# Root sums of four token blocks moved beside the chunks of a hybrid decoder block on eight cores

## Chip, cores and metric

One Trainium2 chip, all 8 cores. Every core runs the same program on its own part of the input (256 of 2048 tokens are its own); there is no communication between them. The metric is the device time in microseconds of the slowest core.

## What is computed

One layer of a decoder block with three branches, and a final norm, all in float32. The parts that matter here:

```python
h = rms_norm(x, norm_g)                       # every token needs 1 / sqrt(mean(x^2) + eps)
proj = h @ w_in
u_ssm, z_ssm, q, k, v, z_attn, q_mem, z_mem, gate_logits = split(proj)
y = s5_ssm(u_ssm, ...)                        # diagonal complex scan over all 2048 tokens
o_ssm = gelu-and-GLU(y) * silu(z_ssm)
o_attn = three head groups of causal dilated window attention (dilation 1, 4, 16) * silu(z_attn)
kv_mem = rms_norm(mem, mem_norm_g) @ w_mem_kv
o_mem = cross attention of q_mem into the 256 memory tokens * silu(z_mem)
merged = sum over branches of sigmoid(gate) * (o_branch @ w_br)
out = rms_norm(x + merged @ w_out, final_norm_g)
```

The reference holds matrix products in float32, so the kernel multiplies in three passes of split operands: each matrix is cut into a high half (a rounded copy made by ScalarE) and a low half (the rest, made by VectorE), and `three_pass` issues high x high, high x low and low x high. A matrix can be multiplied only when both halves are there.

## The kernel before

**Chunks.** The scan and the widest attention group need projections of all 2048 tokens, so each core makes them for 8 chunks (c = 0 to 7) of 256 tokens. A chunk has 8 slots of one pass of TensorE each: six `u` passes (24 matmuls of 256 columns), kept by VectorE, and two `v` passes (24 of 320 columns), kept by ScalarE (`keep_pass`, one slot later). `SLOTS` is the order of (chunk, slot), s = 8c + slot. Pass p needs that pass p - 4 was kept, since four PSUM banks turn. The results go to DRAM by `store_chunk` and come back later as inputs of the scan.

**Jobs.** `job_step(what, j)` handles block j of 256 tokens: 0 to 7 are the chunks, 8 (`NCORES`) the core's own tokens, 9 and 10 the neighbour's 512 tokens before them, 11 (`JOB_MEM`) the memory tokens. Its steps are `sq` (ScalarE, two squares of 128x1024 with their sums, on tokens that SP loads into `xt`, one buffer), `root` (ScalarE), `recip` (VectorE), `spread` (PE, over all partitions, into PSUM), `keep` (ScalarE, into `rinv`), for j of 8 and more `scale` (VectorE, 8 instructions, on `xb`), and `split` (ScalarE high, VectorE low; `h_ready` counts the low ones). `job_slots(chunk, slot)` says beside which pass each step of each engine stands. Before, block c + 1 goes beside chunk c, all of block 8 and most of 9 beside chunk 7, and blocks 10 and 11 in the beats (`JOB_BEATS`).

**Tables.** Beside the passes the matrices of the scan are made, in 8 units of 6 slots (`S_TAB`, `PER`, `table_slot`): w = 0 `output_rows` (VectorE), 1 `transposable`, the input matrix (VectorE), 2 `angles` (VectorE; SP stores `ca_d`), 3 sines and exponentials (ScalarE, L958 to L972; PE's kernel products), 4 `rotations` (VectorE, L1532 to L1534) and `kpad` (ScalarE), 5 `response` (VectorE) and `m3` (ScalarE), then SP's `m3_d` and eight `toep_d` stores in the next slot. Within a slot each engine first keeps a pass, then does its job steps, then its table step.

**Beats.** After the chunks come beats, each with one pair of weight tiles (`load_pair`, `high`, `low`, two raw buffers, two split ones): beats 0 and 1 are `q`, then `k0`, `v0`, `k1`, `v1` (beats 2 to 5), and so on to 54. Pair `N_STAY` is beat 0's. The raw buffers lie over the tables' `bpar`, `sx`, `cpar` and `ss`, so SP waits for `rot_ready` of unit 8 before it loads the first pair. Beside the beats stand the chunk inputs of the scan (`chunk_inputs(v)`, beats in `V_AT`, from `load_v(v)`), the bias tables (`mirrored`, `bias_turn`) and attention.

**Queues.** Every engine takes its instructions in the order of the program. SP issues all DMAs, one after another, and waits at each for the semaphores ahead of it. Waits are written out by hand.

Of the kernel before, what the change touches and what calls it, by code (L numbers as in the profile page):

```python
# [131 lines left out]
V_AT = (2, 3, 4, 4, 5, 5, 5, 6, 7, 8, 9, 10)  # L132
# [15 lines left out]
def build_program(nc, x_all, x_tok, w_all, w_glu, gains, b_gate, b_glu, ssm_lam, ssm_b, ssm_c, ssm_d, rel_bias, buckets,  # L148
# [54 lines left out]
    rq = put(fixed, "rq", [P, 2])  # L203
    rinv = put(fixed, "rinv", [P, 2, OWN])
# [46 lines left out]
    bk, brow = put(r, "bk", [NBUCKET + 1, 3, 384]), put(r, "brow", [NH, 3, 384])  # L251
# [106 lines left out]
    ev_stored = [sem(f"ev_stored{i}") for i in range(2)]  # L358
# [12 lines left out]
    v_loaded = [sem(f"v_loaded{i}") for i in range(2)]  # L371
    v_mm, v_kept, v_red = sem("v_mm"), sem("v_kept"), sem("v_red")
# [67 lines left out]
    def job_slots(chunk, slot):  # L440

        if chunk < NCORES - 1:
            at = {1: ("split",), 2: ("sq",), 3: ("root",), 5: ("recip",), 7: ("spread",)}
            if chunk == 0:
                at = {6: ("root", "recip"), 7: ("spread",)}
            return ([("keep", chunk)] if chunk and slot == 0 else []) + [(what, chunk + 1) for what in at.get(slot, ())]
        own = {1: ("sq",), 2: ("root",), 3: ("recip",), 4: ("spread",), 5: ("keep", "scale"), 6: ("split",)}
        prev = {4: ("sq",), 5: ("root",), 6: ("recip",), 7: ("spread", "keep")}
        if slot == 0:
            return [("keep", chunk)]  # L450
        return ([(what, NCORES) for what in own.get(slot, ())] + [(what, NCORES + 1) for what in prev.get(slot, ())])

    JOB_BEATS = {0: [("scale", 9), ("sq", 10), ("split", 9)], 1: [("root", 10)],
                 2: [("recip", 10), ("spread", 10)], 3: [("keep", 10), ("scale", 10), ("split", 10), ("sq", 11)],
                 4: [("root", 11)], 5: [("recip", 11), ("spread", 11), ("keep", 11)],
                 6: [("scale", 11), ("split", 11)]}
# [58 lines left out]
    with nc.Block() as block:  # L515
        @block.sync
        def _(sp):
# [94 lines left out]
            def store_chunk(c):  # L612

                sp.wait_ge(p1_cols, kept_count(pass_at(c, KS - 1)))
                done = ev_stored[c % 2]
                for e in range(2):
# [3 lines left out]
                                 ).then_inc(done, 16)  # L620
# [3 lines left out]
                             ev[:, c % 2, at:at + 4 * P].rearrange("p (r c) -> p r c", r=2)).then_inc(done, 16)  # L624
                src = ev[:, c % 2, KS * OWN:KS * OWN + SC]
                src = bass.AP(src.tensor, src.offset, [src.ap[0], [4 * P + SC, 2], [1, SC]])
                sp.dma_start(s_d[2 * c:2 * c + 2].rearrange("r p c -> p r c"), src).then_inc(done, 16)
# [12 lines left out]
            for c, i in SLOTS:  # L640
# [43 lines left out]
            def load_v(v):  # L684
                i = v % 2
                if v == 0:
                    for e in range(2):
                        sp.wait_ge(ev_stored[e], 64 * NCORES // 2)
# [12 lines left out]
                if v >= 2:  # L701
                    sp.wait_ge(v_red, 4 * (v - 1))
                sp.dma_start(v_w[:, i, :, :, :].rearrange("p g a c -> p g (a c)"),
                             rot_d[gs, :, 0:2, :].rearrange("g p a c -> p g (a c)")).then_inc(done, 16)
# [59 lines left out]

            load_mirrored(0)
            for b in range(NB):
# [5 lines left out]
                if b == 1:  # L772
                    load_v(0)
                    load_v(1)
# [3 lines left out]
                if b == 1:  # L778
                    load_tokens(JOB_MEM)
                if b == 4:  # L780
# [53 lines left out]
        def _(act):  # L834
# [22 lines left out]
            def job_step(what, j):  # L857
                x = xb[X_SLOT[j]]
                if what == "sq":
                    act.wait_ge(xt_loaded, 16 * (j + 1))  # L860
                    if j >= 4:

                        act.wait_ge(p1_rows, kept_count(pass_at(min(j - 4, NCORES - 1), N_P1 - 1)))
                        act.wait_ge(x_spread, j - 3)
                    for e in range(2):
                        nc.scalar.activation(xt[:, e, :], xt[:, e, :], ACT.Square,
                                             accum_out=r_tok[:, j % 4, e:e + 1]).then_inc(x_sq, 1)
                if what == "root":
                    act.wait_ge(x_sq, 2 * (j + 1))
                    nc.scalar.activation(r_tok[:, j % 4, :], r_tok[:, j % 4, :], ACT.Sqrt, bias=eps[:, 0:1],  # L870
                                         scale=1.0 / D).then_inc(x_root, 1)
                if what == "keep":
                    act.wait_ge(x_spread, j + 1)
                    if j >= 2:
                        act.wait_ge(p1_cols, kept_count(pass_at(min(j - 2, NCORES - 1), KS - 1)))
# [1645 lines left out]
```

## Time and profile before

| | us |
|---|---|
| median of 2 runs | 770.33 (762.89 to 777.77) |
| profiled execution, its own time | 765.87 |
| its span, core 7 (the slowest) | 764.1, granted clock 0.879 |
| spans of the other cores | 743.9 (core 1, clock 0.931) to 759.7 (core 6, clock 0.882) |
| busy of the span on core 7 | PE 92%, VectorE 58%, ScalarE 51%, GpSimd 7% |

The profile is of one execution; times are from the start of core 7's span. PE is the matmul side of TensorE, PEld its weight load, DVE is VectorE, ACT ScalarE, SPq the queue of SyncE that issues DMAs. The granted clock is the mean TensorE clock as a share of 2.4 GHz. A wait is idle time of an engine just before an instruction, with the instruction or transfer that released it. L numbers are lines of the kernel before. In the views some digits of tile names are left out (`u_d` is printed so, `v2_d` as `v_d`, `m3_d` as `m_d`).

### The profile page before, as it was taken

The page shows a single profiled execution, that of the slowest core. Times are in us where ns is not written, and L with a number is a line of the kernel's source. Part 1 is how long each engine was busy: PE and PEld are TensorE (multiplying, and loading weights), DVE is VectorE, ACT ScalarE, POOL GpSimd, SP SyncE. Part 2 cuts the span into 40 slices and gives each one's busy share as a digit, 9 for nine tenths or more (in the row PEclk, how much of TensorE's full clock was granted, in tenths as well). Part 3 has the DMA queues.
Part 4 walks back from the last instruction along what each step waited for, and adds up shares of the span by engine and source line. Part 5 has one row for each costly group of instructions (what it writes and reads, how often), then busy time and mean ns, then how long its engine had stood idle before and what let it go on. Part 6 is the DMA issues. An engine that isn't in the chain of part 4 may idle for free.

```text
span 764.1 us, 12580 instructions; the slowest of 8 cores (743.9 to 764.1 us)
## 1 busy us (share of the span) xinstructions
PE 704.7 (92%) x5080; PEld 675.9 (88%) x5080; DVE 441.0 (58%) x776; ACT 391.4 (51%) x739; POOL 54.1 (7%) x19
## 2 busy tenths in 40 slices
PE   7988999999999978949899999999899998989996
PEld 7968988999999978939888989898899998989995
DVE  4585957786776362464477642735041346977754
ACT  5767366776678552322365452633023587453342
POOL 1000000000000002402034440000000000000000
PEclk9898899998999978979999998978587898888887
DMA  8989765989878998831846447657472643587631
GB/s 236 299 254 281 216 156 146 241 238 229 208 193 199 284 255 232 257 108 26 253 143 207 159 135 196 180 179 186 132 200 76 184 157 115 193 262 258 225 124 55
DMA packets 123029, 146.64 MB, mean 192 GB/s; under 512 B 35351, under 2 KB 107963, under 8 KB 113244
## 3 DMA queue, kind: packets, MB, share of 16 engines
q1 hardware_dynamic: 122972, 145.85, 66.7%
q8 instruction: 40, 0.66, 0.4%
q14 instruction: 17, 0.14, 0.1%
HBM read 115.10 MB, written 30.73 MB: 191 GB/s over the span
## 4 chain that ended last, share of the span: by engine, by line
PE 62%; DVE 14%; DMA 7%; ACT 7%; issue 4%; SPq 4%; DVEq 0%; ACTq 0%
PE bank L1895 16%; PE bank L1896 16%; PE bank L1897 16%; PE bank L2152 2%; PE bank L2151 2%; ACT rgh L854 2%; PE bank L2117 2%; DMA toep<-toep_d 2%; DMA w_raw<-w_all 2%; DMA q_d<-stage 1%; DVE v_t L1648 1%; SPq L623 1%; DVE t L1653 1%; DMA mirrored<-bias_d 1%; DMA xb<-x_all 1%
## 5 line engine op out<-in xcount | busy, mean ns | idle before, releaser
L1335 DVE TENSOR_TENSOR rgl<-w_raw,rgh 128x2048 fp32r<-128x2048 f32 (+1 forms) x36 | 80.9, 2247 | 104.6 <-ACT rgh L854 104.6
L1895 PE MATMUL bank<-hoh,rgh 128*128 128x256 f32 x416 | 132.3, 318 | 0.0
L1896 PE MATMUL bank<-hol,rgh 128*128 128x256 f32 x416 | 126.1, 303 | 0.0
L1897 PE MATMUL bank<-hoh,rgl 128*128 128x256 f32 x416 | 125.8, 302 | 0.0
L1895 PE MATMUL bank<-h1h,w1h 128*128 128x256 f32 x384 | 114.5, 298 | 6.0 <-DVE w1l L1320 4.1
L1896 PE MATMUL bank<-h1l,w1h 128*128 128x256 f32 x384 | 112.4, 293 | 0.0
L1897 PE MATMUL bank<-h1h,w1l 128*128 128x256 f32 x384 | 112.3, 292 | 0.0
L854 ACT ACTIVATE rgh<-w_raw 128x2048 fp32r<-128x2048 f32 (+1 forms) x47 | 88.3, 1879 | 41.5 <-PE bank L1897 34.0
L1895 PEld LDWEIGHTS bank<-hoh,rgh 128*128 128x128 f32 x416 | 89.4, 215 | 3.2 <-issue 2.4
L1896 PEld LDWEIGHTS bank<-hol,rgh 128*128 128x128 f32 x416 | 89.2, 214 | 2.6 <-issue 2.3
L1897 PEld LDWEIGHTS bank<-hoh,rgl 128*128 128x128 f32 x416 | 88.9, 214 | 0.0
L1895 PEld LDWEIGHTS bank<-h1h,w1h 128*128 128x128 f32 x384 | 78.3, 204 | 8.0 <-DVE h1l L1351 4.2
L1896 PEld LDWEIGHTS bank<-h1l,w1h 128*128 128x128 f32 x384 | 78.5, 204 | 0.0
L1897 PEld LDWEIGHTS bank<-h1h,w1l 128*128 128x128 f32 x384 | 78.4, 204 | 0.0
L830 POOL TENSOR_TENSOR rgl<-w_raw,rgh 128x2048 fp32r<-128x2048 f32 x11 | 50.7, 4610 | 341.9 <-ACT rgh L854 341.9
L1648 DVE TENSOR_TENSOR v_t<-bank,v_w 128x224 f32<-128x224 f32 x96 | 32.6, 381 | 52.5 <-ACT uown L1107 52.5
L1895 PE MATMUL bank<-wvh,h1h 128*128 128x320 f32 x128 | 41.4, 324 | 5.3 <-DVE wvl L1392 4.4
L1896 PE MATMUL bank<-wvl,h1h 128*128 128x320 f32 x128 | 40.8, 319 | 0.0
L1895 PE MATMUL bank<-oh,rgh 128*128 128x256 f32 x128 | 38.7, 302 | 2.2 <-DVE ol L1808 1.6
L1897 PE MATMUL bank<-wvh,h1l 128*128 128x320 f32 x128 | 40.7, 318 | 0.0
L1896 PE MATMUL bank<-ol,rgh 128*128 128x256 f32 x128 | 38.5, 301 | 0.0
L1897 PE MATMUL bank<-oh,rgl 128*128 128x256 f32 x128 | 38.5, 301 | 0.0
(357 smaller groups left out, 1649.5 us busy)
## 6 DMA issues: line engine op xcount, KB each, us to landing
w_raw<-w_all SPq DMA_DIRECT2D x50, 1024.0 KB, 6.3
xb<-x_all SPq DMA_DIRECT2D x13, 1024.0 KB, 8.4
xt<-x_tok SPq DMA_DIRECT2D x12, 1024.0 KB, 9.0
u_d<-ev SPq DMA_DIRECT2D x16, 384.0 KB, 8.7
v_u<-u_d SPq DMA_DIRECT2D x48, 128.0 KB
q_d<-stage SPq DMA_DIRECT2D x8, 512.0 KB, 4.5
qraw<-q_d SPq DMA_DIRECT2D x7, 512.0 KB, 9.6
ca_d<-ca SPq DMA_DIRECT2D x8, 384.0 KB, 6.9
```

The lines of the kernel that those rows point to most:

```text
L623: sp.dma_start(v2_d[2 * c:2 * c + 2].rearrange("r p c -> p r c"), ev[:, c % 2, at:at + 4 * P].rearrange("p (r c) -> p r c", r=2)).then_inc ...
L830: nc.gpsimd.tensor_tensor(lo, w_raw[:, i % 2, :, 0:kt, :], hi.bitcast(F32), ALU.subtract).then_inc(w_lo_pool, 1)
L854: nc.scalar.activation(pair_parts(i)[0][:, :, 0:kt, :], w_raw[:, i % 2, :, 0:kt, :], ACT.Copy).then_inc(w_hi, 1)
L1335: nc.vector.tensor_tensor(lo, w_raw[:, i % 2, :, 0:kt, :], hi.bitcast(F32), ALU.subtract).then_inc(w_lo, 1)
L1648: ins = nc.vector.tensor_tensor(v_t[:, e, 2 * g:2 * g + 2, :, :], val[:, 2 * g:2 * g + 2, :, :], w[:, g, :, :].unsqueeze(2).to_broadcast(( ...
L1653: nc.vector.tensor_reduce(t12[:, e, gs, :, :].rearrange("p g h k -> p (g h) k"), v_t[:, e, :, :, :], AX.X, ALU.add).then_inc(v_red, 1)
L1895: nc.tensor.matmul(out, ah, bh, start=(start and n == 0), stop=False)
L1896: nc.tensor.matmul(out, ah, bl, start=False, stop=False)
L1897: mm = nc.tensor.matmul(out, al, bh, start=False, stop=(stop and n == len(pairs) - 1))
L2117: mm = nc.tensor.matmul(psum[3 + a][:, NC * e:NC * (e + 1)], v_m3[:, i, g, :], v_u[:, i, g, :], start=True, stop=True)
L2151: nc.tensor.matmul(out, ca3[:, g, :], xs[:, TG * o + g, :], start=True, stop=False)
L2152: mm = nc.tensor.matmul(out, toep3[:, g, :], uown[:, TG * o + g, :], start=False, stop=True)
```

## The change

- The tables start one slot later (`S_TAB` 12 to 13).
- `sq`, `root`, `recip`, `spread` and `keep` of blocks 8, 9, 10 and 11 stand beside chunks 3, 4, 5 and 6 (`SIDE_JOB`), each with the next chunk's block: `sq` of the side block in slot 4, both roots in slot 5 (before, the chunk's was in slot 3), both reciprocals in slot 6, both spreads in slot 7. Their sums and spread values get tiles of their own (`r_side`, `rinv_side`, the second half of PSUM bank 4). `xt` is loaded in the order of `NORMS`: two loads beside each of chunks 3 to 5, one beside 6, and none later.
- Block 8 is scaled in slot 6 of chunk 6 and split in slot 3 of chunk 7, block 9 scaled in slot 4 and split in slot 6, block 10 scaled in slot 7 and split in beat 0, block 11 scaled in beat 2 and split in beat 6. The row of `rinv` for attention (`rq_row`) is copied in slot 3 of chunk 6.
- SP: `store_chunk` is cut in two, `store_inputs` (u, one slot sooner) and `store_values`, with semaphores of their own. In chunk 7 the first two weight pairs are loaded in slot 4 (before, 3), with block 10's input behind them; after chunk 7 come `store_inputs(7)`, the third pair, `load_v(0)`, `store_values(7)`, `mirrored`, `load_v(1)`. Block 11's input is loaded at beat 1 (before, 4).
- Chunk inputs of the scan stand one or more beats sooner (`V_AT`), and PE waits only for their `v_u` and `v_m3`, VectorE for `v_w`.
- The high and low pieces of the value weights go two per k at k = 1 to 4 of the first stage, and block 1 is split after that loop.

```diff
-V_AT = (2, 3, 4, 4, 5, 5, 5, 6, 7, 8, 9, 10)
+V_AT = (1, 2, 2, 3, 4, 4, 5, 5, 6, 7, 8, 9)
...
-    S_TAB, PER = 12, 6
-    ALL_TAB = (6, 8, 9, 10, 11)
+    S_TAB, PER = 13, 6
+    ALL_TAB = (6, 8, 9, 11, 12)
+    SIDE_JOB = {3: NCORES, 4: NCORES + 1, 5: NCORES + 2, 6: NCORES + 3}
+    NORMS = [0, 1, 2, 3] + [j for c in range(3, 7) for j in (c + 1, SIDE_JOB[c])]
...
     def job_slots(chunk, slot):
+        if chunk == 0:
+            return {6: [("root", 1), ("recip", 1)], 7: [("spread", 1)]}.get(slot, [])
+        if chunk == NCORES - 1:
+            return {0: [("keep", chunk), ("keep", NORMS[-1])], 3: [("split", NCORES)], 4: [("scale", NCORES + 1)],
+                    6: [("split", NCORES + 1)], 7: [("scale", NCORES + 2)]}.get(slot, [])
+        at = {0: [("keep", chunk)], 1: [("split", chunk + 1)], 2: [("sq", chunk + 1)], 3: [("root", chunk + 1)],
+              5: [("recip", chunk + 1)], 7: [("spread", chunk + 1)]}
+        if chunk in SIDE_JOB:
+            side = SIDE_JOB[chunk]
+            at.update({3: [], 4: [("sq", side)], 5: [("root", chunk + 1), ("root", side)],
+                       6: [("recip", chunk + 1), ("recip", side)], 7: [("spread", chunk + 1), ("spread", side)]})
+        if chunk - 1 in SIDE_JOB:
+            at[0].append(("keep", SIDE_JOB[chunk - 1]))
+        if chunk == NCORES - 2:
+            at[6].append(("scale", NCORES))
+        return at[slot] if slot in at else []
...
+    JOB_BEATS = {0: [("split", NCORES + 2)], 2: [("scale", JOB_MEM)], 6: [("split", JOB_MEM)]}
...
             def load_tokens(j):
-                if j:
-                    sp.wait_ge(x_sq, 2 * j)
+                if norm_at(j):
+                    sp.wait_ge(x_sq, 2 * norm_at(j))
...
+                if i == 0 and c:
+                    store_inputs(c - 1)
                 if i == 1 and c:
-                    store_chunk(c - 1)
+                    store_values(c - 1)
                 table_slot(s)
                 if i == 3 and c < NCORES - 1:
+                    load_tokens(SIDE_JOB[c] if c in SIDE_JOB else c + 2)
+                    load_queries(c + 1)
+                if i == 5 and c in SIDE_JOB and c < NCORES - 2:
                     load_tokens(c + 2)
-                    load_queries(c + 1)
-                if i == 2 and c == NCORES - 1:
-                    load_tokens(NCORES + 1)
-                if i == 5 and c == NCORES - 1:
-                    load_tokens(NCORES + 2)
-                if c == NCORES - 1 and i == 3:
+                if c == NCORES - 1 and i == 4:
                     sp.wait_ge(k_mm, NU)
                     sp.wait_ge(ba_ready, NU)
                     sp.wait_ge(rot_ready, NU)
                     load_pair(N_STAY)
                     load_pair(N_STAY + 1)
+                    load_x(NCORES + 2)
+            store_inputs(NCORES - 1)
             load_pair(N_STAY + 2)
-            load_x(NCORES + 2)
-            store_chunk(NCORES - 1)
...
                 if v == 0:
                     for e in range(2):
-                        sp.wait_ge(ev_stored[e], 64 * NCORES // 2)
+                        sp.wait_ge(u_stored[e], 32 * NCORES // 2)
+                    sp.wait_ge(v_stored[0], 32 * NCORES // 2)
+                    sp.wait_ge(m3_kept, 16 * NU)
+                    sp.wait_ge(rot_kept, 16 * NU)
...
+            load_v(0)
+            store_values(NCORES - 1)
             load_mirrored(0)
+            load_v(1)
...
-                if b == 1:
-                    load_v(0)
-                    load_v(1)
...
-                pe.wait_ge(v_loaded[i], 96 * (v // 2 + 1))
+                pe.wait_ge(v_loaded[i], 80 * (v // 2 + 1))
...
-                else:
-                    pe.wait_ge(x_kept, N_JOB)
```

## Rows read from the trace of the kernel before

**Rows 1.** Chain that ended last, 128 to 275: start us, us, what

```profile
154.90 0.53 PE bank L1911 x4
...
254.01 12.04 DMA w_raw<-w_all
...
272.97 1.24 PE bank L1911 x4
```

**Rows 2.** Busy time by stretch, PE (instructions), PE clock, DMA share, GB/s

```profile
293.40:420.00 126.60, 109.60 (x776) 0.91 0.58 175
128.10:154.90 26.80, 26.80 (x216) 0.95 0.81 198
```

**Rows 3.** Waits of PE, 225 to 400: us in total, times, longest

```profile
PE bank L1895 <- DVE hpl L1351: 11.3, 1, 11.3
PE bank L1911 <- DVE r_tok L1341: 6.7, 1, 6.7
PE bank L2117 <- DMA v_w<-rot_d: 2.8, 1, 2.8
PE bank L2095 <- DMA mirrored<-bias_d: 2.6, 1, 2.6
PE bank L2166 <- ACT rinv L878: 1.4, 1, 1.4
```

**Rows 4.** The same view as rows 2, just behind the 11.3 us

```profile
336.00:340.00 4.00, 3.39 (x16) 0.50 0.78 262
```

**Rows 5.** Timeline of DVE, chunk 3, and unit 6: start us, us, what [idle before]

```profile
133.52 1.04 DVE L1305 TENSOR_TENSOR ca<-pw_sar,cpar 128x864 f32<-128x864 f32 x1
...
137.09 2.29 DVE L1351 TENSOR_TENSOR h1l<-xb,h1h 128x2048 fp32r<-128x2048 f32 x1
...
142.49 1.28 DVE L1400 TENSOR_TENSOR wvl<-qraw,wvh 128x512 fp32r<-128x512 f32 x2
...
146.45 0.39 DVE L1411 TENSOR_SCALAR sx<-sx 128x432 f32<-128x432 f32 x1
...
152.38 0.20 DVE L1532 TENSOR_TENSOR w_sl<-sm,sc 128x42 f32<-128x42 f32 x1 [4.88 <-ACT rot L972]
...
153.86 0.15 DVE L1341 RECIPROCAL r_tok<-r_tok 128x2 f32<-128x2 f32 x1
...
233.58 0.20 DVE L1532 TENSOR_TENSOR w_sl<-sm,sc 128x42 f32<-128x42 f32 x1 [4.88 <-ACT rot L972]
```

**Rows 6.** Timeline of ACT, chunk 3

```profile
137.96 1.08 ACT L866 ACTIVATE xt<-xt 128x1024 f32<-128x1024 f32 x1
...
146.87 0.56 ACT L958 ACTIVATE ss<-sx 128x432 f32<-128x432 f32 x1 [3.80 <-DVE sx L1411]
...
147.91 1.28 ACT L961 ACT_TABLE_LOAD   x1
...
152.25 1.72 ACT L981 ACTIVATE kpad<-bank 16x128 f32<-16x128 f32 x6
```

**Rows 7.** Timeline of SP's DMA queue, chunk 3, and chunk 7 beside the weights

```profile
134.99 6.72 SPq L587 DMA_DIRECT2D toep_d<-kpad  x8
...
142.23 1.06 SPq L618 DMA_DIRECT2D u_d<-ev  x2
...
146.61 0.59 SPq L537 DMA_DIRECT2D xt<-x_tok  x1
...
256.58 12.55 SPq L587 DMA_DIRECT2D toep_d<-kpad  x8
```

**Rows 8.** Landing: of the xt loads, 100 to 370, and of u_d (KB, median us)

```profile
DMA to landing us min/median/max: 6.1/8.8/10.9
...
u_d<-ev SPq DMA_DIRECT2D x12, 384.0 KB, 8.7
```

**Rows 9.** Timeline of DVE, last rotations, and the scale of block 8

```profile
251.59 0.36 DVE L1534 TENSOR_TENSOR rot<-sm,ss 128x192 f32<-128x192 f32 x1
...
264.20 3.25 DVE L1346 SCALAR_TENSOR_TENSOR xb<-xb,g_in,rinv 128x256 f32<-128x256 f32 x8 [8.11 <-ACT rinv L878]
```

More of the change, by code:

```diff
@@ L203, in build_program @@
     rq = put(fixed, "rq", [P, 2])
+    r_side = put(fixed, "r_side", [P, 4, 2])
     rinv = put(fixed, "rinv", [P, 2, OWN])
@@ L250, in build_program @@
     qraw = put(list(r), "qraw", [P, KD, 2, 2, 2 * 16])
-    bk, brow = put(r, "bk", [NBUCKET + 1, 3, 384]), put(r, "brow", [NH, 3, 384])
+    bk = put(r, "bk", [NBUCKET + 1, 3, 384])
+    brow, rinv_side = put(list(r), "brow", [NH, 3, 384]), put(list(r), "rinv_side", [P, 4, OWN])
     wa_r = [w1_r[0], w1_r[0] + 16 * 1024]
@@ L357, in build_program @@
     rq_row_kept, rq_mm, rq_kept = sem("rq_row_kept"), sem("rq_mm"), sem("rq_kept")
-    ev_stored = [sem(f"ev_stored{i}") for i in range(2)]
+    u_stored = [sem(f"u_stored{i}") for i in range(2)]
+    v_stored = [sem(f"v_stored{i}") for i in range(2)]
     m_mm, m_ev = sem("m_mm"), sem("m_ev")
@@ L371, in build_program @@
     v_loaded = [sem(f"v_loaded{i}") for i in range(2)]
+    vw_loaded = [sem(f"vw_loaded{i}") for i in range(2)]
     v_mm, v_kept, v_red = sem("v_mm"), sem("v_kept"), sem("v_red")
@@ L440, in job_slots @@
     def job_slots(chunk, slot):
[L442 to L456, printed above, removed]
+        if chunk == 0:
+            return {6: [("root", 1), ("recip", 1)], 7: [("spread", 1)]}.get(slot, [])
@@ new lines, in job_slots, with norm_at, root_of, rinv_of @@
+        if chunk - 1 in SIDE_JOB:
[3 more added lines that the diff above has]
+        return at[slot] if slot in at else []
+    def norm_at(j):
+        return NORMS.index(j)
+    def root_of(j):
+        return r_tok[:, j % 4, :] if j < NCORES else r_side[:, j - NCORES, :]
+    def rinv_of(j):
+        return rinv[:, j % 2, :] if j < NCORES else rinv_side[:, j - NCORES, :]
+    def spread_of(j):
+        return psum[4][:, 0:OWN] if j < NCORES else psum[4][:, OWN:2 * OWN]
@@ L619, in store_chunk, with store_values @@
                                  ev[:, c % 2, 0:KS * OWN].rearrange("p (n c) -> p n c", n=KS)[:, :, NJ * e:NJ * (e + 1)]
-                                 ).then_inc(done, 16)
+                                 ).then_inc(u_stored[c % 2], 16)
+            def store_values(c):
                 sp.wait_ge(p1_rows, kept_count(pass_at(c, N_P1 - 1)))
@@ L703, in load_v @@
                 sp.dma_start(v_w[:, i, :, :, :].rearrange("p g a c -> p g (a c)"),
[L704 removed]
+                             rot_d[gs, :, 0:2, :].rearrange("g p a c -> p g (a c)")).then_inc(vw_loaded[i], 16)
             def load_third(o):
@@ L1013, in _ @@
                     first_scores_high(k - 1)
-                if k == 0:
-                    job_step("split", 1)
-                if k == 2:
+                if k == 1:
                     act.wait_ge(w_loaded[P_V % 2], 16 * (P_V // 2 + 1))
-                if k >= 2:
-                    for e in range(4 * (k - 2) // 3, 4 * (k - 1) // 3):
-                        high_piece(P_V, e)
+                if 1 <= k <= KD // 2:
+                    for e in range(2):
+                        high_piece(P_V, 2 * (k - 1) + e)
             first_scores_high(KD - 1)
+            job_step("split", 1)
             job_step("sq", 1)
@@ L1033, in _ @@
                     table_slot(s)
-                if c == NCORES - 1 and i == 5:
+                if c == NCORES - 1 and i == 6:
                     high(N_STAY)
-                if c == NCORES - 1 and i == 6:
-                    act.wait_ge(x_kept, NCORES + 1)
-                    for out, own in zip(residues_first(rq_row[:, :]), residues_last(rinv[0:1, NCORES % 2, :])):
+                if c == NCORES - 2 and i == 3:
+                    act.wait_ge(x_kept, norm_at(NCORES) + 1)
+                    for out, own in zip(residues_first(rq_row[:, :]), residues_last(rinv_side[0:1, 0, :])):
                         nc.scalar.activation(out, own, ACT.Copy).then_inc(rq_row_kept, 1)
@@ L1587, in _ @@
                     first_scores_low(k - 1)
-                if k == 1:
-                    job_step("split", 1)
-                if k >= 2:
-                    for e in range(4 * (k - 2) // 3, 4 * (k - 1) // 3):
-                        low_piece(P_V, e)
+                if 1 <= k <= KD // 2:
+                    for e in range(2):
+                        low_piece(P_V, 2 * (k - 1) + e)
             first_scores_low(KD - 1)
+            job_step("split", 1)
             for c, i in SLOTS:
@@ L1605, in _ @@
                 table_slot(s_at)
-                if c == NCORES - 1 and i == 5:
+                if c == NCORES - 1 and i == 6:
                     low(N_STAY)
@@ L1901, in job_step @@
                 if what == "spread":
-                    pe.wait_ge(x_rstd, j + 1)
-                    if j and SPREAD_BANK[j - 1] == SPREAD_BANK[j]:
-                        pe.wait_ge(x_kept, j)
-                    if SPREAD_BANK[j] == 5:
-                        pe.wait_ge(m3_done, 2 * NU)
+                    n = norm_at(j)
+                    pe.wait_ge(x_rstd, n + 1)
+                    if n:
+                        pe.wait_ge(x_kept, n if j < NCORES else n - 1)
                     if j == 0:
```

62 lines of the change are left out of this document (32 added, 30 removed).

## Prediction

> **What bounds the kernel now.** I read the spans by core first (the time table above has them): all eight cores do the same work, the slowest is core 7 with the lowest clock, and everything below is core 7's. Then the chain that ended last: it names where the end is set. Through chunks 3 to 6 it is PE itself; at 254.01 it leaves for the first main weight pair, 12.04 us, and comes back at 272.97 with the two row-sum spreads that PE had been held for [rows 1]. Beat 0 starts at 273.5, right behind them. The busy time by stretch shows what is left to win: in chunk 3 PE has no idle time at all, in 293.4 to 420 it is idle 17.0 of 126.6 us [rows 2]. The waits of PE say on what: 11.3 us for the low half of token block 10, 6.7 for the reciprocal of block 9 in chunk 7, 2.8 for the first `v_w` loads, 2.6 for `mirrored`, 1.4 for block 11's root [rows 3]. After the 11.3 us the granted clock is 0.50, the lower of the two levels, and PE issues 16 matmuls in 3.39 us, where chunk 3 at 0.95 has 216 in 26.8, or 27 in that time: such a stall costs some 2 us more [rows 2, 4].
>
> So the stalls that the change aims at are real: 24.8 us, and 3 to 4 us of low clock. What has to be asked is what stands beside the chunks where the root sums go. There the tables (8 units of 6 slots) are a second chain: VectorE makes the angles, ScalarE the sines and exponentials, VectorE the rotations. In the timeline VectorE ends the angles at 146.84, ScalarE starts at 146.87 and ends at 152.35 (5.5 us with one table load of 1.28; the kpad copies start as it ends), VectorE sat idle 4.88 us for it and starts the rotations at 152.38; 1.3 us later comes the reciprocal of block 4, at 153.86, and PE spreads it at 154.90 [rows 1, 5, 6]. The slack of PE over this chain is 0.9 us at the end of chunk 3. Both engines take instructions in order, so whatever is put between angles and rotations moves it.
>
> **The change, part by part.** Unit 2 (rotations at 152.4 before) is the model. The tables start one slot later (S_TAB 13), but up to unit 1 they are not paced by PE, so their real time stays. *Order.* In slot 1 of chunk 3 VectorE now has the low split of block 4 ahead of `output_rows`. It waits for ScalarE until 137.1 in both kernels; before, the three 1.07 us products of `output_rows` (from 133.52) filled that wait. Now they follow: 137.1 + 2.2 (split) + 3.2 (rows) + 7.5 (from 139.3 to 146.8: input matrix, keep, scores, angles [rows 5]) + 0.4 (one keep more) = 150.5, so +3.7. *The tokens of block 8.* SP issues their load in slot 3, behind the value stores (2.1), the 8 `toep_d` stores (6.72 for the eight), `dpar` and `ca_d`; only the `u_d` stores (1.1) are gone from its way: 145.0 instead of 146.61 [rows 7]. An xt load lands after 8.8 us [rows 8]: 153.8. ScalarE's two squares (1.08 each [rows 6]) stand in slot 4 ahead of the sines: 156.0, the sine table 1.3, the block 5.5: rotations at 162.4, +10.0. The squares could cost nothing if the load had landed by 148.3, and 2.1 more at the longest landing, 10.9 [rows 8]; I take the median, 8.8. *PE.* The root (1.9 with its load) now comes behind the block, the reciprocal behind the rotations: 164.2. PE is done at 154.9 and waits 9.3 us.
>
> Units 3 to 7 in the same way, each from rotations to rotations. Prices: rotations 1.2, keep 0.35, scores 1.3, `output_rows` 3.2, input matrix 2.95, angles 3.2, split 1.9 + 2.2, block 5.5, kpad 1.7, root 1.9, scale of a block 3.3 [rows 5, 6, 9]. Unit 3: root and kpad before the response 3.9, rows 3.3, matrix 2.9, keep and split 2.5, angles 3.2, block 5.7: 21.5. Unit 4: 2.1 + 3.6 + 0.8 (for the reciprocals) + 3.0 + 3.2 + 5.5 + split 4.0 = 22.2. Unit 5: 1.3 + 1.6 + 0.5 + 3.6 + 3.3 + 3.5, then root 2.0, load 1.3, block 5.5 = 22.6. Unit 6 is unit 2 again (slot 4 of chunk 6, block 11's tokens): angles 19.1 after unit 5's rotations, then tokens, squares and load, 5.6, and the block = 30.2. These four are 96.5; before, 152.38 to 233.58 is 81.2 [rows 5]: +15.3. Unit 7: rotations and reciprocals 1.8, the scale of block 8 3.3, response 0.5, rows 3.3, matrix 3.0, angles 3.8, block 5.5, then the split of block 8, which the change puts ahead of the rotations, 4.1 = 25.3 where the trace has 17.2 (from 233.58 to 251.95 less the 1.2 of the rotations): +8.1. The last rotations thus end at 251.95 [rows 9] + 10.0 + 15.3 + 8.1 = 285.4. PE loses 9.3 us in chunk 3, about 2.4 in 5 and 8.7 in 6, is done with chunk 7 at about 290 and not the last.
>
> *First weight pair.* Its raw buffer holds the angles, so its load waits for the last rotations: 285.4 + 1.1 (issue) + 12.0 [rows 1] + 1.9 + 2.3 (halves) = 302.7. Block 8 is split by then, so the 6.7 us wait goes, but the weights take its place: beat 0 starts at 302.7 instead of 273.5, **+29.2**. Bounds: +14 (both xt loads in time and 3 us of chain hidden) to +36 (both at 10.9 us, SP held longer).
>
> *Beats 0 to 2.* SP's eight `toep_d` stores took 12.55 us beside the weights [rows 7]; the stores of chunk 7's inputs then go out at about 301.5 to 303. `load_v(0)` is now right behind and waits for them to land, 8.7 us [rows 8]; queued behind it are `store_values`, `mirrored`, `load_v(1)` and every later pair. It issues at 311 to 315 and lands at 323 (an estimate from the same 8.7); PE wants it at the end of beat 1, 317, and `mirrored` comes 4 us later. Beat 2 starts some 27 us after beat 0, before 20: **+7** (0 to +10).
>
> *From beat 2.* Gone: 11.3 + 2.0 of clock, 2.8 + 1.6, 1.4: 19.1. New: chunk input 3 stands at beat 3 while its load waits for `bias_mm` of beat 2 on SP: 3. **-16.1** (-24, all idle time of rows 2 with clock, to -12).
>
> *Costed at nothing.* The pieces of the value weights two per k at k = 1 to 4 and block 1's split behind the loop: ScalarE and VectorE do the same work, PE's 4.4 us wait there can shrink by 1 and the first tables start 1 later; -1 to +1. The separate `u`, `v` and `vw` semaphores: fewer waits, and the u stores one slot sooner, in a queue that PE does not wait for; if that cover went, 1 us. `rq_row`, `rinv_side`, the wait of v1 on the scale of block 11: done long before; 0.
>
> Two rules of the Trainium skill bear on prices here, and neither is in the sum. The trace has a table load at 1.28 us, and the block of 5.5 us has no gap beside it [rows 6]. The Trainium skill, page "ScalarE: Activation LUTs", section "What ACT_TABLE_LOAD costs", puts a drain of about 1.38 us to each switch; by that rule, as an estimate, the four loads that the change puts into the chain would add 5.5 us and the time be 791.5. The trace has the 1 MB token load at 8.8 us. The page "DMA: Bandwidth & Descriptors" of the Trainium skill, section on measured bandwidth, has 6.15 us for 1 MB with the core alone; by that, as an estimate, the two waits would be 2.65 us shorter each and the time 780.7.
>
> **Sum.** 29.2 + 7.0 - 16.1 = +20.1 on the execution's own 765.87: **786.0 us**. The median of the two runs shown is 770.33, 4.5 above the profiled one, and the two lie 15 apart, so I leave the sum where it is.
>
> **Rivals.** (1) *The tokens are in time.* If both xt loads land before the angles end, 2 x 6 us go: 774. For it: the shortest landing is 6.1 us [rows 8]; against: SP can't issue them sooner than `ca_d` lets it. (2) *The other side: the tables keep their pace.* The one slot more between tables and passes swallows squares and roots, and the rotations of unit 7 end one slot late, 3.5 us. Then the weights come at about 273 as before and only the gains are left, 19.1 and 2.6 less 0 to 3: about 746. It decides at the angles of unit 2: at 147 it is right, at 150 not. For it: ScalarE is busy only 0.5 of the span; against: VectorE's 4.88 us idle are a wait in a chain, not room. (3) *The DMA engines fill up.* Chunks 3 to 5 get 1 MB more each; at the 198 GB/s and 0.81 of chunk 3 [rows 2] that is about 0.15 of its 26.8 us more, 0.96. Landings of 10.9 instead of 8.8 in four chains and `toep_d` issues of 12.55 instead of 6.72 before one of them [rows 7]: +14, 800. (4) *It doesn't do what it says*: the 11.3 us wait stays because block 10's input comes late. Its load is issued behind the two weight pairs, about 288, and has until beat 4; small.
>
> **How the numbers follow.** The sum as worked out 0.45, (1) 0.20, (2) 0.13, (3) 0.20, (4) 0.02. About 2% (15 us) is what a measurement of this kernel can tell from no change. The forecast case lies 20 above the profiled run and 16 above the median: three quarters of it slower, one quarter within; (1) within; (2) mostly faster; (3) slower. Faster 0.10, same 0.38, slower 0.52. The range 757 to 801 leaves out half of (2) and the upper edge of (3); the forecast case alone is 776 to 796.
>
> **What would show it.** Right: the angles of unit 2 end near 150, ScalarE waits for xt in chunks 3 and 6, PE waits for r_tok at the spreads that end chunks 3 and 6 (9 us each), the last rotations end past 275, PE waits for the first pair's halves at beat 0 and for v_u or mirrored at beat 1, and no wait for hpl is left. Wrong: PE without idle time in chunk 3, the weight pair issued near 257, beat 0 near 273.

## Result, and the profile after

The changed kernel is slower than before by 3.3%: 789.82 us median of 11 runs against 762.69 of 10, ratio 1.0329, 95% interval 1.0284 to 1.0374. Its profiled execution took 786.93 us (span 785.1 on core 7, granted clock 0.879 as before); 786.0 was forecast. Two experiments have only a ratio in the table below, since one half of the chip ran slower than the other in their profiled executions.

**The chain.** The page of the kernel after, the chain by engine and by line:

```profile
PE 43%; DVE 16%; ACT 14%; DMA 12%; SPq 7%; issue 6%; DVEq 0%; ACTq 0%
PE bank L1922 11%; PE bank L1923 10%; PE bank L1924 10%; DMA xt<-x_tok 4%; DMA w_raw<-w_all 2%; SPq L607 2%; PE bank L2178 2%; PE bank L2177 2%; ACT rgh L877 2%; PE bank L2143 2%; DVE v_t L1675 2%; ACT xt L889 2%; DMA v_m<-m_d 2%; DMA toep<-toep_d 1%; SPq L723 1%
```

`xt<-x_tok`, the load of a block's tokens, is the first line on it that is not a matmul. The same chain in order of time (start us, us, what) through chunk 3, chunk 5, chunk 6, and from the first weight pair into beat 2:

```profile
143.55 7.26 DMA xt<-x_tok
150.83 2.19 ACT xt L889 x4
153.04 1.28 ACT L981
154.34 0.57 ACT ss L981
...
214.73 6.11 DMA xt<-x_tok
220.86 2.19 ACT xt L889 x4
223.07 1.28 ACT L893
...
243.26 6.15 DMA xt<-x_tok
249.44 2.19 ACT xt L889 x4
...
284.90 1.69 SPq L543
...
297.12 2.05 SPq L607
...
300.12 5.62 DMA u_d<-ev
305.80 0.72 SPq L723
...
317.68 8.46 DMA w_raw<-w_all
```

Where the chain of before was PE through these chunks [rows 1], it is now a token load, ScalarE's squares on it (L889), then a table load and the sines (L981) or the root (L893). From 284.9 it is SP's queue: pair, `toep_d` stores (L607), landing of the `u` stores, `load_v(0)` (L723), and the fourth weight pair, issued at 317.68.

**Waits.** PE, 60 to 330 (us in total, times, longest), and then 320 to 450:

```profile
PE bank L1937 <- DVE r_tok L1365: 17.0, 3, 7.0
PE bank L1922 <- DVE rgl L1359: 8.8, 1, 8.8
PE bank L2143 <- DMA v_m<-m_d: 2.5, 1, 2.5
PE bank L2121 <- DMA mirrored<-bias_d: 1.3, 1, 1.3
...
PE bank L2143 <- DVE t L1680: 6.4, 4, 4.3
PE bank L2143 <- DMA v_m<-m_d: 4.7, 2, 4.0
PE bank L2143 <- issue: 3.6, 1, 3.6
```

The waits of before for `hpl` (11.3), `v_w` and `rinv` are gone, and that for `r_tok` in chunk 7 has become three at the ends of chunks 3, 5 and 6 [rows 3]. New are those at the chunk inputs (L2143): 14.7 us in beats 2 to 5.

**Three stretches.** Each kernel's busy time from beat 0 to the first k-by-q matmul, on to the first of memory attention, and to the end (us, then busy us of PE, PEld, DVE, ACT, POOL, each with its instructions, PE clock, DMA share, GB/s). After, then before (whose first row starts 0.35 us ahead of beat 0):

```profile
297.50:414.70 117.20, 99.27 (x652) 92.21 (x652) 51.99 (x123) 32.19 (x78) 18.27 (x4) 0.88 0.62 173
414.70:607.80 193.10, 185.16 (x1331) 172.71 (x1331) 83.85 (x140) 77.59 (x156) 33.28 (x7) 0.88 0.58 169
607.80:785.10 177.30, 164.84 (x1222) 161.43 (x1220) 111.00 (x146) 92.35 (x126) 0.00 (x0) 0.86 0.51 169
```

```profile
273.50:388.30 114.80, 96.68 (x656) 92.66 (x654) 53.80 (x116) 41.87 (x93) 19.24 (x5) 0.87 0.65 184
388.30:586.10 197.80, 191.79 (x1339) 179.74 (x1340) 91.47 (x159) 77.67 (x157) 31.47 (x7) 0.85 0.57 169
586.10:764.10 178.00, 165.76 (x1222) 162.32 (x1220) 111.12 (x146) 92.12 (x126) 0.00 (x0) 0.85 0.51 169
```

Beat 0 starts 23.6 us later (first matmul at 297.47, before at 273.85); what follows takes 487.6 us instead of 490.3. So the span is 21.0 longer, and the beats give back 2.6 only. PE's idle time in the three stretches did not fall at all: 38.3 us after, 36.4 before (the sums of the rows less PE's busy time).

Below, three numbers describe a profiled execution: *tables*, the sines of unit 7 less those of unit 1 (the start of the loop shifts by up to 4 us between executions, and unit 1 is not yet slowed); *beat 0*, its first matmul less the sines of unit 1; *rest*, the span less beat 0's start. Before: 119.1, 147.7, 490.3. After: 147.7, 171.6, 487.6. They come from rows like these, ScalarE's timeline of after (units 1 and 7; 273.60 - 125.88 = 147.7):

```profile
125.88 0.57 ACT L981 ACTIVATE ss<-sx 128x432 f32<-128x432 f32 x1 [7.04 <-DVE sx L1436]
...
273.60 0.56 ACT L981 ACTIVATE ss<-sx 128x432 f32<-128x432 f32 x1 [7.13 <-DVE sx L1436]
```

### The profile page after: what moved, and what is told of

Read it like the earlier page. It is cut to its first block, busy times and chain, and to the rows that moved or that the text cites. A ratio compares the mean times of both kernels' runs of the same rounds, so it can differ in the third digit from the quotient of the medians.

```text
span 785.1 us, 12587 instructions; the slowest of 8 cores (766.6 to 785.1 us)
## 1 busy us (share of the span) xinstructions
PE 706.8 (90%) x5080; PEld 673.7 (86%) x5080; DVE 437.5 (56%) x776; ACT 389.9 (50%) x737; POOL 55.0 (7%) x19
## 4 chain that ended last, share of the span: by engine, by line
PE 43%; DVE 16%; ACT 14%; DMA 12%; SPq 7%; issue 6%; DVEq 0%; ACTq 0%
PE bank L1922 11%; PE bank L1923 10%; PE bank L1924 10%; DMA xt<-x_tok 4%; DMA w_raw<-w_all 2%; SPq L607 2%; PE bank L2178 2%; PE bank L2177 2%; ACT rgh L877 2%; PE bank L2143 2%; DVE v_t L1675 2%; ACT xt L889 2%; DMA v_m<-m_d 2%; DMA toep<-toep_d 1%; SPq L723 1%
## 5 line engine op out<-in xcount | busy, mean ns | idle before, releaser
L1922 PE MATMUL bank<-hoh,rgh 128*128 128x256 f32 x416 | 130.5, 314 | 8.8 <-DVE rgl L1359 8.8
L1923 PE MATMUL bank<-hol,rgh 128*128 128x256 f32 x416 | 123.8, 298 | 0.0
L1924 PE MATMUL bank<-hoh,rgl 128*128 128x256 f32 x416 | 123.5, 297 | 0.0
L1922 PEld LDWEIGHTS bank<-hoh,rgh 128*128 128x128 f32 x416 | 87.0, 209 | 12.2 <-DVE rgl L1359 9.1
L1923 PEld LDWEIGHTS bank<-hol,rgh 128*128 128x128 f32 x416 | 86.9, 209 | 2.7 <-issue 2.3
L1924 PEld LDWEIGHTS bank<-hoh,rgl 128*128 128x128 f32 x416 | 86.4, 208 | 0.0
L2143 PE MATMUL bank<-v_u,v_m 128*128 128x256 f32 x96 | 29.5, 454 | 17.1 <-DMA v_m<-m_d 7.1
L889 ACT ACTIVATE xt<-xt 128x1024 f32<-128x1024 f32 x24 | 25.2, 1058 | 33.9 <-DMA xt<-x_tok 33.9
```

The source lines that it names most:

```text
L889: nc.scalar.activation(xt[:, e, :], xt[:, e, :], ACT.Square, accum_out=root_of(j)[:, e:e + 1]).then_inc(x_sq, 1)
L1922: nc.tensor.matmul(out, ah, bh, start=(start and n == 0), stop=False)
L1923: nc.tensor.matmul(out, ah, bl, start=False, stop=False)
L1924: mm = nc.tensor.matmul(out, al, bh, start=False, stop=(stop and n == len(pairs) - 1))
L2143: mm = nc.tensor.matmul(psum[3 + a][:, NC * e:NC * (e + 1)], v_m3[:, i, g, :], v_u[:, i, g, :], start=True, stop=True)
```

## Experiments

Theory A, mine: the token loads and the order of the steps on ScalarE lengthen the chain of the tables, and chunk inputs that come a beat sooner (theory B) eat the gain of the beats. Rival C: four more loads fill the DMA engines, whatever the order. One table has the results of the twelve experiments; edits and expectations follow. In some expectations the letters stand otherwise (in e1 "theory A" is what is called B here), so the text behind each says which is meant.

| run | ratio to before, interval | tables | beat 0 | rest |
|---|---|---|---|---|
| before | 1 | 119.1 | 147.7 | 490.3 |
| changed | 1.0329 (1.0284 to 1.0374) | 147.7 | 171.6 | 487.6 |
| e1 inputs later | 1.0230 (1.0168 to 1.0293) | 144.5 | 168.0 | 479.8 |
| e2 squares behind sines | 1.0333 (1.0290 to 1.0375) | 145.7 | 168.8 | 485.9 |
| e3 both | 1.0193 (1.0166 to 1.0220) | 146.3 | 169.3 | 475.6 |
| e4 no side loads | 1.0084 (1.0052 to 1.0116) | 131.3 | 153.8 | 478.6 |
| e5 side roots late | 1.0259 (1.0212 to 1.0305) | 140.5 | 163.3 | 488.4 |
| e6 tables a slot sooner | 1.0253 (1.0177 to 1.0329) | | | |
| e7 e5 + e6 + e1 | 0.9947 (0.9918 to 0.9976) | 131.2 | 152.9 | 478.9 |
| e8 before + inputs sooner | 1.0117 (1.0071 to 1.0163) | | | |
| e9 e7, tokens out of the way | 0.9966 (0.9931 to 1.0000) | 128.2 | 149.9 | 481.4 |
| e10 e7 + inputs sooner | 1.0127 (1.0059 to 1.0195) | 132.3 | 154.0 | 491.6 |
| e11 e7, no side loads | 0.9893 (0.9836 to 0.9951) | 128.4 | 150.1 | 474.6 |
| e12 before + stores apart | 1.0036 (0.9984 to 1.0089) | 119.1 | 144.3 | 491.2 |

**e1.** Ten of the twelve inputs go one beat later, input 2 goes two, and input 6 stays in beat 5.

```diff
-V_AT = (1, 2, 2, 3, 4, 4, 5, 5, 6, 7, 8, 9)
+V_AT = (2, 3, 4, 4, 5, 5, 5, 6, 7, 8, 9, 10)
```

> The changed kernel with the chunk inputs back in their beats of before (V_AT 2, 3, 4, 4, 5, ...); the loads of the first two still go out ahead of beat 0. Theory A (the beats give nothing back because the chunk inputs come a beat sooner, behind splits of weights that have not landed and behind the scale of the memory tokens): of the 14.7 us of new waits at them in beats 2 to 5 some 10 go, time about 777, ratio to before about 1.019. Rival B (the waits are those of SP's queue and move with the inputs): the same waits stand one beat later, time 785 to 789, ratio 1.03 or more. In both the beats start near 297.

Theory B of the list above, which this expectation calls A, holds: a ratio 1.0% lower (the two intervals overlap by 0.001) and 7.8 us less behind beat 0; the rival's 1.03 or more lies outside the interval. Stretch one of e1, and PE's waits at the chunk inputs and `mirrored` from 290 to 450:

```profile
294.50:398.10 103.60, 92.67 (x644) 88.20 (x644) 51.41 (x111) 31.03 (x74) 18.66 (x4) 0.92 0.66 188
```

```profile
PE bank L2121 <- DMA mirrored<-bias_d: 6.0, 1, 6.0
PE bank L2143 <- DMA v_m<-m_d: 3.5, 1, 3.5
...
PE bank L2143 <- DVE t L1680: 1.5, 2, 1.0
```

The 13.6 us that this stretch is shorter are not all gain, since one chunk input (8 matmuls, 3.0 us) has moved into the next, which is 6.8 longer. But 17.1 us of waits at the inputs (from beat 1 on) have become 5.0, while that for `mirrored` has grown from 1.3 to 6.0. How they arise can be read in the changed kernel's beat 2, in four timelines (SP, ScalarE, VectorE, PE):

```profile
317.68 1.25 SPq L543 DMA_DIRECT2D w_raw<-w_all  x1
...
326.17 1.91 ACT L877 ACTIVATE rgh<-w_raw 128x2048 fp32r<-128x2048 f32 x1 [12.11 <-DMA w_raw<-w_all]
327.98 0.21 ACT L1129 ACTIVATE vown<-bank 128x64 f32<-128x64 f32 x1
...
328.47 0.69 DVE L1675 TENSOR_TENSOR v_t<-bank,v_w 128x224 f32<-128x224 f32 x2 [12.24 <-ACT uown L1131]
...
331.17 1.31 PE L2143 MATMUL bank<-v_u,v_m 128*128 128x256 f32 x4 [4.32 <-DVE t L1680]
...
340.56 3.25 DVE L1371 SCALAR_TENSOR_TENSOR xb<-xb,g_in,rinv_side 128x256 f32<-128x256 f32 x8 [5.54 <-DMA xb<-x_all]
```

Input 0 is computed by 317, but ScalarE keeps it only behind the high half of the next weights, whose load SP had issued behind `load_v(1)`; VectorE weighs it behind that; and input 1 needs the banks. Later in the same beat (340.56) the scale of block 11 waits for its input and stands in front of VectorE's weighing in the same way. By its place in the order this is behind the 3.6 us of PE put down to "issue" (until 346.42); no run took it out.

**e2.** In `job_slots`, `sq` of the side block moves from slot 4 to slot 5, ahead of the roots.

```diff
-            at.update({3: [], 4: [("sq", side)], 5: [("root", chunk + 1), ("root", side)],
+            at.update({3: [], 5: [("sq", side), ("root", chunk + 1), ("root", side)],
```

> The changed kernel with the squares of the side tokens one slot later, behind the sines of units 2 and 6. Theory A (the landing of the tokens sits in the chain of the tables): ScalarE starts the sines of unit 2 when the angles are ready, near 150.7 instead of 154.3, and those of unit 6 near 251.3 instead of 252.9; together 5.3 us, beat 0 near 292, time about 781.5, ratio 1.026. PE's wait at the end of chunk 3 goes down by only 1 us, to about 6. Rival C (the DMA engines are full, and the order on ScalarE does not matter): rotations of unit 7 stay within 2 us of 283, ratio 1.03 to 1.035.

Theory A missed: the sines of unit 2 did start 24.2 us after unit 1's instead of 28.5, but those of unit 7 are as late as e1's, whose chunks are the changed kernel's. The ratio is in the rival's range; its reason is another matter (e9). PE still waits 6.6 us at a spread: the chunk's own root now stands behind sines *and* squares, and the next chunk's matmuls wait for it.

**e3.** The two edits together.

> The edits of the two kernels before this together. If both theories A hold they add up: 5 us at beat 0 and 10 us behind it, time about 772, ratio about 1.013. If the waits at the chunk inputs are SP's (B) or the order is of no account (C), 777 to 787, ratio 1.02 to 1.033.

The interval lies almost wholly inside e1's: only the inputs' part shows. The sum of the two theories, 1.013, lies outside it.

**e4.** `load_tokens` of blocks 8 to 11 left out; ScalarE's wait ahead of the squares counts only the loads that are left (not shown).

```diff
-                    load_tokens(SIDE_JOB[c] if c in SIDE_JOB else c + 2)
+                    if c not in SIDE_JOB:
+                        load_tokens(c + 2)
```

> The changed kernel without the four loads of own, neighbour and memory tokens: the squares are taken of what lies in the buffer, so those four root sums are of the wrong tokens; every other instruction stays. Theory A (ScalarE's waits for these loads, 10.9 in chunk 3, 11.4 in chunk 5, 8.6 in chunk 6): of them 3.6, 5.1 and 1.7 us stand in the chain of the tables, so rotations of unit 7 end near 273, beat 0 near 287, time about 777, ratio 1.019. Rival C (4 MB less on full engines): over 15 us go in chunks 3 to 6, PE without a wait there, ratio 1.01 or less. Rival D (the side work itself, squares, roots and reciprocals, makes the chain longer and not the loads): beat 0 stays past 293, ratio 1.027 or more.

The loads are worth 2.4% (1.0329 to 1.0084): 16.4 us of the tables' 28.7, 13.2 if e1 is taken for the changed kernel. That is more than the 10 I had read off ScalarE's waits, as C forecast. But C said that PE would wait no more, and it still waits 5.6 us for `r_tok`; and SP's eight `toep_d` stores, which would show full engines, take 4.17 us here and 4.33 in the changed kernel (first row the changed kernel, second e4):

```profile
209.85 4.33 SPq L607 DMA_DIRECT2D toep_d<-kpad  x8
```

```profile
205.19 4.17 SPq L607 DMA_DIRECT2D toep_d<-kpad  x8
```

What I had left out, as I read the order of the program, is the load behind each side load. Both go through the one buffer `xt`, the second is issued only when the side squares have run, and ScalarE's squares of block c + 2 come late in their turn; no run shows this share by itself. Rival D is out. So position stood against capacity, and e9 tells these apart.

**e5.** The chunk's own root and reciprocal go back to slots 3 and 5; the side block's follow later. Chunk 7 and the waits of `spread` and `keep` are changed to match (not shown).

```diff
-            at.update({3: [], 4: [("sq", side)], 5: [("root", chunk + 1), ("root", side)],
-                       6: [("recip", chunk + 1), ("recip", side)], 7: [("spread", chunk + 1), ("spread", side)]})
+            at.update({5: [("recip", chunk + 1), ("sq", side)], 6: [], 7: [("spread", chunk + 1), ("root", side)]})
         if chunk - 1 in SIDE_JOB:
-            at[0].append(("keep", SIDE_JOB[chunk - 1]))
+            side = SIDE_JOB[chunk - 1]
+            at[0].append(("recip", side))
+            at[3] = at[3] + [("spread", side)]
+            at[5] = at[5] + [("keep", side)]
```

> The changed kernel with each chunk's own root and reciprocal back in slots 3 and 5, ahead of the sines, and only the side block's steps late: squares in slot 5, root in slot 7, reciprocal in slot 0 of the next chunk, its spread in slot 3, kept in slot 5. The loads stay where they are. Theory A2 (what the run without loads left, 12 us at the sines of unit 7 against before, is that the chunk's own root waits behind sines and side squares): PE's 17 us of waits at the spreads go, ScalarE's waits for tokens stay only in chunk 5, sines of unit 7 stand 12 to 18 us later against those of unit 1 than before (28.7 in the changed kernel), ratio to before 1.012 to 1.02. Rival C2 (the four loads make the stores, the queries and the other loads late by sharing the DMA engines): not more than 4 us go, ratio 1.028 or more.

Between the two theories. The waits for `r_tok` are gone, but not PE's waits at the spreads. PE, 150 to 290:

```profile
PE bank L1940 <- ACT rinv_side L904: 11.4, 3, 4.2
PE bank L1925 <- DVE rgl L1362: 6.8, 1, 6.8
```

The own block's spread shares a bank with the side block's and waits until ScalarE has kept that one; the tables are 21.4 us late, not 12 to 18. Beat 0 comes 5 to 8 us sooner.

**e6.**

```diff
-    S_TAB, PER = 13, 6
-    ALL_TAB = (6, 8, 9, 11, 12)
+    S_TAB, PER = 12, 6
+    ALL_TAB = (6, 8, 9, 10, 11)
...
-                if c == NCORES - 1 and i == 4:
+                if c == NCORES - 1 and i == 3:
```

> The changed kernel with the tables one slot sooner as before (S_TAB 12, first five steps in slots 6, 8, 9, 10, 11, first weight pairs issued in slot 3 of chunk 7). The sines of units 2 and 6 then stand in slot 3, ahead of the side squares in slot 4. Theory A (order in the slots, 3.7 us of the prediction, and squares out of the sines' way, which brought 4.1 us at unit 2 and 2.0 at unit 7 in the run with later squares): 5 to 9 us less at beat 0, ratio 1.022 to 1.027. Rival (the chain runs over the roots and spreads, where the slots of the tables don't matter): within 2 us, ratio 1.031 to 1.035.

The ratio falls in A's range, but its interval reaches to the rival's. The chunks of its profiled execution point to A: on cores 4 to 7 the sines of unit 7 stand 138.2 to 146.0 us behind those of unit 1, in the changed kernel 144.0 to 147.7 on the same cores.

**e7.** e5, e6 and e1 together.

> The edits of the two kernels before this and the chunk inputs in their beats of before, together. If A2, A and the 1.0% of the chunk inputs add up: 10 + 7 + 8 us off the 786, about 761, ratio 1.000 to 1.008. If the loads on the DMA engines hold the chunks (C2): ratio 1.015 or more.

Faster than before by 0.5% (the interval lies below 1), and more than the sum promised. The tables are 12.1 us late (28.7 in the changed kernel), 9.3 less than in e5: with the own roots early, the slot does count. The rest is 11.4 us shorter than before.

**e8.** The kernel before with `V_AT` of the change, `store_chunk` cut in two, `vw_loaded` on its own, and

```diff
+            load_v(0)
+            store_values(NCORES - 1)
             load_mirrored(0)
+            load_v(1)
```

> The kernel before with the chunk inputs' part of the change alone: V_AT one beat sooner, inputs and values of a chunk stored separately, the loads of the first two chunk inputs ahead of beat 0. Root sums and tables as before. Theory B2 (inputs sooner cost time by themselves: they stand behind splits of weights that have not landed, and the two loads push the weight pairs back): 5 to 9 us slower, ratio 1.007 to 1.012. Rival (they fill the 11.3 us in which PE waits for the low half of block 10, and cost only where that wait is gone): within 3 us of before, ratio 0.996 to 1.004.

B2: 1.2% slower. By the ratio the chunk inputs do not pay by filling the wait for `hpl`; e12 takes apart how much of it is `V_AT`.

**e9.** In e7, the tokens' load of slot 3 goes ahead of the table's stores on SP, and the side squares and the load behind them go from slot 5 to 6.

```diff
-            at.update({5: [("recip", chunk + 1), ("sq", side)], 6: [], 7: [("spread", chunk + 1), ("root", side)]})
+            at.update({6: [("sq", side)], 7: [("spread", chunk + 1), ("root", side)]})
...
-                table_slot(s)
                 if i == 3 and c < NCORES - 1:
                     load_tokens(SIDE_JOB[c] if c in SIDE_JOB else c + 2)
                     load_queries(c + 1)
-                if i == 5 and c in SIDE_JOB and c < NCORES - 2:
+                table_slot(s)
+                if i == 6 and c in SIDE_JOB and c < NCORES - 2:
                     load_tokens(c + 2)
```

> The fastest kernel so far (late side roots, tables a slot sooner, chunk inputs in their beats of before), with SP issuing the side tokens ahead of the table's stores of slot 3, and the side squares and the load behind them in slot 6 instead of 5. Its ScalarE still waits 6.2 us in chunk 4 and 8.7 in chunk 5 for tokens, and its sines of unit 7 stand 12.2 us later against unit 1's than before. Theory A3 (those two waits are the order of SP's queue and of ScalarE's slots): half of the 15 us goes, 4 to 7 us at the sines of unit 7, ratio 0.985 to 0.990. Rival (the landings themselves are the limit, each slot given away comes back as a wait of PE for the roots): within 2 us, ratio 0.993 to 0.997.

**e11.** e7 without the side loads.

> The fastest kernel so far without the four side loads: those four root sums are of the wrong tokens. Theory A (loads and order are two separate prices, and the order is paid back already): its 12 us at the sines of unit 7 against before go down to 2 to 4 and the first weight pair is issued near 256, ratio 0.980 to 0.987. Rival (what is left comes from the squares and roots that ScalarE must do): more than 7 us stay, ratio 0.988 or more.

These two belong together. Sines of units 1 and 7, e9 first (all loads there), then e11 (no side loads):

```profile
126.03 0.57 ACT L984 ACTIVATE ss<-sx 128x432 f32<-128x432 f32 x1 [7.14 <-DVE sx L1439]
...
254.20 0.57 ACT L984 ACTIVATE ss<-sx 128x432 f32<-128x432 f32 x1 [4.83 <-DVE sx L1439]
```

```profile
126.18 0.57 ACT L987 ACTIVATE ss<-sx 128x432 f32<-128x432 f32 x1 [7.14 <-DVE sx L1442]
...
254.55 0.57 ACT L987 ACTIVATE ss<-sx 128x432 f32<-128x432 f32 x1 [4.83 <-DVE sx L1442]
```

128.2 against 128.4 on the slowest cores, 127.2 against 126.1 by the median of the eight: with the loads in a better place they cost the tables about 1 us at most, so C is out for the chunks. The comparison is not quite clean, since e9 also moved the squares and e11 left them in slot 5. The 7 to 9 us against before that stay are not the loads'; e11 met its rival's mark (over 7 us stay), and I take them for the squares and roots themselves, which no run left out. In time e9 came to its rival's 0.993 to 0.997, and its forecast of 4 to 7 us missed: the 3 us at beat 0 do not show in the ratio, whose interval covers e7's. e11's ratio lies lower than e9's, but their intervals overlap; whether the 7 us less of rest are the loads' doing stays open.

**e10.** e7 with `V_AT` of the change.

> The fastest kernel so far (0.9947) with V_AT of the change, one beat sooner. Theory B (inputs sooner cost by where they stand, whatever the tables do): 7 to 10 us slower, ratio 1.004 to 1.009. Rival (the cost was that of the late weights in the changed kernel, and goes when beat 0 starts sooner): within 3 us, ratio 0.991 to 0.999.

1.8% slower than e7, with 12.7 us more in the rest (7.6 by the median of the eight cores), and more than forecast: the cost does not depend on late weights.

**e12.** e8 with `V_AT` of before.

> The kernel before with separate stores and the first two chunk inputs' loads ahead of beat 0, but V_AT as before. Theory B (the beat in which the inputs stand is what costs, and the 1.2% of the run with both edits is V_AT's): ratio 0.996 to 1.003, since the 2.8 us of v_w go and mirrored comes 3 to 4 us later. Rival (the two loads, 10 to 13 us of SP ahead of the weight pairs, are what costs): ratio 1.007 to 1.012.

Not told apart from before, so of the 1.2% of e8 some 0.8% are `V_AT`'s (the intervals just overlap, so this is the weakest of the three pairs).

**The prices.** PE's granted clock is 0.879 on core 7 in before and in the changed kernel, but 0.897 to 0.933 on the slowest cores of the others, so the rest of one slowest core mixes waits and clock. Beside its means stand those of the median of all eight cores of each execution, and of PE's idle time in it, which shows the waits alone (us):

| kernels | rest, slowest core | rest, median core | PE idle in it, median core |
|---|---|---|---|
| root sums in the beats, `V_AT` of before (before, e12) | 490.7 | 483.3 | 40.3 |
| root sums beside the chunks, `V_AT` of before (e1, e3, e7, e9, e11) | 478.1 | 470.8 | 31.3 |
| root sums beside the chunks, new `V_AT` (changed, e2, e4, e5, e10) | 486.4 | 480.7 | 39.0 |

So moving the root sums, with what else of the change e12 does not have, is worth 12.5 to 12.7 us in the beats, and the new `V_AT` takes 8.3 to 9.9 of it back. In waits of PE alone it is 9.0 us, and 7.7 back. What remains stands against 23.6 us at beat 0.

## Why the prediction was right, and where it was not

The forecast case came: slower, 786.0 against 786.9 for the profiled execution, with the mechanism named (tables as a second chain, lengthened by token loads, reciprocals late at the ends of the chunks, the first weight pair late). The sum of +20.1 against +21.0 flatters it, though, and that the number came within 1 us is luck: its three terms were off by 5.6, 3.8 and 10.3 us and cancel. It also stands on one execution of 765.87; by the ratio of all runs the change costs 3.3%, which is 25 us on the median of 762.69.

- *Unit 2 and the other units.* Forecast for the rotations of units 2 to 7: 162.4, 183.9, 206.1, 228.7, 258.9, 284.2. Measured: 159.8, 180.9, 206.0, 231.7, 258.5, 283.1. The token load landed at 150.8, not 153.8; in chunk 5, where I had ScalarE wait for nothing, it waited 11.4 us for tokens issued at 214.7, behind the `toep_d` stores. The working has two slips besides: 146.61 less the 1.1 of the `u_d` stores is 145.5, not 145.0 (it was 143.55), and 156.0 + 1.3 + 5.5 is 162.8, not 162.4.
- *PE's waits at the spreads.* 9.3, 2.4 and 8.7 forecast; 7.0, 5.4 and 4.6 measured, 17.0 in all against 20.4.
- *First weight pair, +29.2.* It measured +23.6. The pair was issued at 284.9, against a forecast of 285.4, but ScalarE began its high half 8.3 us later, not 12.0 plus the issue; the 12.04 of before [rows 1] was one landing and no price:

```profile
293.18 1.91 ACT L877 ACTIVATE rgh<-w_raw 128x2048 fp32r<-128x2048 f32 x1 [3.39 <-DMA w_raw<-w_all]
```

- *Beats 0 to 2, +7.* It measured +3.2: bias turn of beat 2 at 318.44, beat 2 at 320.2, before 293.4 [rows 2]. `load_v(0)` was issued at 305.8, five us sooner than thought, and PE waited 2.5 for `v_m` and 1.3 for `mirrored`.
- *From beat 2, -16.1.* **This is the step that failed**: it measured -5.8 (+26.8 at beat 2, +21.0 at the end), outside the bounds of -24 to -12. What should go went (the 1.6 us that the sum sets beside the 2.8 stand in no row). But I gave the sooner chunk inputs one new wait of 3 us, and they had 14.7 in this stretch. I looked at when their loads land, and not at what stands ahead of keeping and weighing them on ScalarE and VectorE. e1, e8 and e10 show the price from three sides: 1.0%, about 0.8% and 1.8%.
- *Costed at nothing.* The edit of the separate stores was: e12 is within 0.9% of before. The pieces of the value weights and the row scales were not tried alone.
- *Rivals.* (1), tokens in time: it did not come; e4 and e9 show what it is worth, and that another order could have had it. (2) did not come: PE had waits in chunk 3. (3), full DMA engines, is refuted for the chunks by e9 against e11 and by `toep_d` issues of 4.3 to 4.5 us ahead of the token loads, where it had 12.55. (4) did not come.
- *The two rules cited.* In the chain after, the table load at 153.04 takes 1.28 us, starts 0.02 behind the squares, and the sines start 0.02 behind it. The Trainium skill, page "ScalarE: Activation LUTs", section "What ACT_TABLE_LOAD costs", has a drain of 1.38 us with each load. The trace does not show that drain here. The token loads in the chain took 6.11, 6.15, 7.26 and 9.50 us from issue to use. The Trainium skill, page "DMA: Bandwidth & Descriptors", section "Measured", has 6.15 us for 1 MB with the core alone, of a load that GpSimd issued and without the issuing. Two of the four agree with that. The 8.8 us that I took was too long for both waits of the sum, 7.26 in chunk 3 and 6.15 in chunk 6.

## What to carry to other kernels

A step moved "beside" busy work joins every queue that it passes: what decides is what stands ahead of it and behind it on each in-order engine, and the second user of its buffer. Work that consumes early results must be moved together with what keeps and weighs them, or the early part only waits in another place (no run here moved both). Where a change bundles several moves, time each alone: here one part was worth 12.7 us, another took back 8.3 of it, and an unlucky order cost 23.6 us ahead of the beats, which a better one cut to 5.2 or less.

## What was not expected of the hardware

SP took 4.33 us to issue eight `toep_d` stores at 209.85, but 9.20 for the same eight right behind two weight pairs and a block input (3 MB):

```profile
289.96 9.20 SPq L607 DMA_DIRECT2D toep_d<-kpad  x8
```

The same view as for the three stretches, for the time of each of the two issues:

```profile
209.85:214.18 4.33, 4.33 (x32) 4.33 (x31) 4.23 (x6) 0.00 (x0) 0.00 (x0) 0.86 0.76 149
289.96:299.16 9.20, 1.69 (x8) 1.69 (x9) 4.93 (x4) 4.66 (x4) 0.00 (x0) 0.55 1.00 376
```

While the short one ran, the 16 DMA engines were busy for 0.76 of the time, while the long one ran for all of it (1.00); the 12.55 us of before [rows 7] had 1.01. So in these three the issuing is slow where the engines are full at that moment. Whether it is the full engines or the burst issued just ahead, no run took apart.

The same chunk code differs by 3.2 us in *tables* between two executions (147.7 and 144.5, changed and e1), and the cores of one execution differ by up to 5.5 (e7, 128.5 to 134.0). So a difference of that size between two profiles, as the 3 us of e9 and e11 to e7, is a hint and no more.
